# Gated-DeltaNet sample heads: stacked float32r state updates, state products spread among dense units, five state buffers, a head norm behind the third store

## What was changed

The eight update matmuls of a round (masked kd against u, float32) become two float32r matmuls of 512 columns over 96 rows: kd is held as three stacked copies of 32 rows (rounded, rounded, remainder) and u as rounded, remainder, rounded, masked by sequence on VectorE. For that, k is turned by ordinary matmuls, three for the samples and one for a prompt block, in place of one transpose, and gc and gd are made on 96 rows. The product of tmat and vb joins the accumulation of `deltas` in place of an own product and an add. From the second head on, two dense units are issued inside the eight state products. Five state buffers replace three. The head norm's go-ahead (`gate_free`) waits for the third store of a sample state, and the last store is awaited before `mixer_done`.

```diff
...
+        def stacked(n):
+
+            return slice(0, n if n == P else 3 * n)
+
+        def stacks(n):
+
+            return [slice(0, n)] if n == P else [slice(n * k, n * k + n) for k in range(3)]
...
-                 conv=3, head=8, hl=8, aba=4, gc=6, aprod=7, az=4, ascz=2, asco=6, assz=2, asso=3,
+                 conv=3, head=8, hl=8, aba=4, gc=6, aprod=7, az=4, ascz=2, asco=6, assz=3, asso=2,
...
-        OUT_SHIFT, OUT_C_STATES, OUT_C_SO8, OUT_A_ROWS, OUT_A_STATE = 1, 1, 3, 10, 11
+        OUT_SHIFT, OUT_C_STATES, OUT_C_SO8, OUT_A_ROWS, OUT_A_STATE, OUT_A_THIRD = 1, 1, 3, 10, 11, 12
...
+            worn = Map(m.at + 4 * NSEQ * P, y_a)
...
-                t["kdm"] = m("kdmA", [32, NSEQ, P])
-                t["zT"] = m("zTA", [P, 32])
+                for k in (3, 4):
+                    t["s0", k] = worn(f"s0A{k}", [P, NSEQ, P])
+                t["kdS"] = Map(y_at, y_a)("kdSA", [P, 6, P], F32R)
+                t["um"] = m("umA", [3 * 32, NSEQ, P], F32R)
+                t["zS"] = m("zSA", [P, 3, 32])
+                t["zh"] = m("zhA", [P, 32], F32R)
                 t["wr"] = m("wrA", [P, 6, 2 * 32])
...
-            load_state(pool, tA[1], 2, "A", state_in, 3)
+            load_state(pool, tA[1], 2, "A", state_in, 5)
+            pool.wait_ge(sem("A_decays_spent"), 2)
+            for h in (3, 4):
+                load_state(pool, tA[1], h, "A", state_in, 5)
             return sample_states(pool, e, stored, tA[1], 6, "A", state_in,
-                                 lambda h: o["gdn_s"][0, :, h].rearrange("b k v -> k b v"), 3)
+                                 lambda h: o["gdn_s"][0, :, h].rearrange("b k v -> k b v"), 5, 2)
...
                     load_state(pool, t, h + held, tag, src, held)
+                if h == told:
+                    pool.nop().then_inc(sem("copied_out"), 1)
...
-                pe.matmul(ps[0:n, 1, 0:6], m["ui"][:, :], t["g"][0:n, :], start=True, stop=True)
-                pe.matmul(ps[0:n, 1, 8:14], m["same"][:, :], t["g"][0:n, :], start=True, stop=True)
+                for rows in stacks(n):
+                    pe.matmul(ps[rows, 1, 0:6], m["ui"][:, :], t["g"][0:n, :], start=True, stop=True)
+                    pe.matmul(ps[rows, 1, 8:14], m["same"][:, :], t["g"][0:n, :], start=True, stop=True)
...
-                    mm = pe.transpose(cell(2, h, n, P), k_, ident[:, :])
+                    for rows in stacks(n):
+                        mm = pe.matmul(ps[rows, 4 + h // 4, h % 4 * P:h % 4 * P + P], k_, ident[:, :], start=True, stop=True)
...
-                        pe.matmul(ps[:, j, h * CL:(h + 1) * CL] if n == P else cell(0, h, P, n),
-                                  t["kb"][u, h, :], t["tt"][u, h, :], start=True, stop=True)
-                    for u in blocks(n):
+                        mm = pe.matmul(ps[:, j, h * CL:(h + 1) * CL] if n == P else cell(0, h, P, n),
+                                       t["kb"][u, h, :], t["tt"][u, h, :], start=True, stop=True)
+                    for u in blocks(n) if n == P else ():
                         mm = pe.matmul(ps[u, 2 + h // 4, h % 4 * P:h % 4 * P + P], t["tt"][u, h, :], t["vb"][u, h, :], start=True, stop=True)
                 e.mark(mm, "wz")
...
-                    def deltas(h):
-                        pe.wait_ge(sem(f"A_s0_{h % 3}"), 16 * (h // 3 + 1))
+                    def deltas(h, pauses):
+                        pe.matmul(pairs(ps[:, 4, 0:64])[:, :, 0, :], t["vb"][0:32, h, :], seqs(t["tt"][0:32, h, :]),
+                                  start=True, stop=False, skip_group_check=True)
+                        pe.wait_ge(sem(f"A_s0_{h % 5}"), 16 * (h // 5 + 1))
                         for k in range(NSEQ):
                             u = slice(2 * TS * k, 2 * TS * k + 2 * TS)
-                            mm = pe.matmul(ps[:, 4, u], t["s0", h % 3][:, k, :], t["wr"][:, h, u], start=True, stop=True)
+                            mm = pe.matmul(ps[:, 4, u], t["s0", h % 5][:, k, :], t["wr"][:, h, u], start=False, stop=k == NSEQ - 1,
+                                           skip_group_check=True)
+                            if pauses and k in (1, 4):
+                                weave(1)
                         e.mark(mm, "ss_z")
 
-                    deltas(0)
+                    deltas(0, False)
                     for h in range(6):
                         e.need("ss_zT_kept")
                         if h:
                             e.need("ss_s_kept")
-                        e.mark(pe.transpose(ps[0:32, 5, 0:P], t["zT"][:, :], ident[:, :]), "ss_zt")
+                        e.mark(pe.transpose(ps[0:96, 5, 0:P], t["zS"][:, :, :].rearrange("p c t -> p (c t)"), ident[:, :]), "ss_zt")
                         if h < 5:
-                            deltas(h + 1)
-                        weave(U["assz"])
+                            deltas(h + 1, True)
+                        weave(U["assz"] - (2 if h < 5 else 0))
                         e.need("ss_z_kept")
                         pe.matmul(ps[:, 5, 0:32], t["z"][0:32, h, :], t["dt"][0:32, h, :], start=True, stop=True)
-                        for k in range(NSEQ):
-                            mm = pe.matmul(psf[:, k * P:(k + 1) * P], t["kdm"][:, k, :], t["z"][0:32, h, :], start=True, stop=True)
+                        for k in range(2):
+                            mm = pe.matmul(ps[:, k, :].rearrange("p (b v) -> p b v", v=P), t["kdS"][0:96, h, :],
+                                           t["um"][:, 4 * k:4 * k + 4, :], start=True, stop=True)
...
-                e.link(dve.tensor_copy(R("gc"), ps[0:n, 1, 0:6]))
-                e.link(dve.tensor_tensor(R("gd"), ps[0:n, 1, 8:14], R("gc"), SUB))
+                rows = stacked(n)
+                e.link(dve.tensor_copy(t["gc"][rows, :], ps[rows, 1, 0:6]))
+                e.link(dve.tensor_tensor(t["gd"][rows, :], ps[rows, 1, 8:14], t["gc"][rows, :], SUB))
...
-                e.link(dve.tensor_tensor(t["kd"][0:n, :, :], region(2, n, P), bc(R("gd"), 2, P), MUL))
+                e.link(dve.tensor_tensor(t["kd"][rows, :, :], region(2, rows.stop, P), bc(t["gd"][rows, :], 2, P), MUL))
...
                     e.mark(dve.tensor_tensor(pairs3(t["wr"][:, :, :], 1), chunks(q_, TS), chunks(t["eg"][:, :, :], TS), MUL), "mats")
                     dve.nop().then_inc(sem("A_decays_spent"), 1)
+                    e.link(dve.tensor_copy(t["kdS"][rows, :, :], t["kd"][rows, :, :]))
+                    last = slice(64, 96)
+                    e.link(dve.tensor_tensor(t["kdS"][last, :, :], t["kd"][last, :, :], t["kdS"][last, :, :].bitcast(F32), SUB))
...
-                    e.link(dve.tensor_copy(pairs3(t["wr"][:, :, :], 0), chunks(w_, TS)))
-                e.mark(dve.tensor_copy(t["zb"][0:n, :, :], region(1, n, P)), "wz_kept")
+                    e.mark(dve.tensor_copy(pairs3(t["wr"][:, :, :], 0), chunks(w_, TS)), "wz_kept")
+                    dve.nop().then_inc(sem("A_decays_spent"), 1)
+                if n == P:
+                    e.mark(dve.tensor_copy(t["zb"][0:n, :, :], region(1, n, P)), "wz_kept")
...
-                    def masked(h):
-                        e.link(dve.tensor_tensor(t["kdm"][:, :, :], bc(t["kd"][0:32, h, :], 1, NSEQ), bc(seqmask, 2, P), MUL))
-
                     def deltas_out(h):
                         e.need("ss_z")
                         e.link(dve.tensor_copy(seqs(ybuf[:, YA + h, t0:t0 + n]), pairs(ps[:, 4, 0:64])[:, :, 1, :]))
-                        e.mark(dve.tensor_copy(seqs(t["zT"][:, :]), pairs(ps[:, 4, 0:64])[:, :, 0, :]), "ss_zT_kept")
-                        s0 = t["s0", h % 3][:, :, :]
+                        made = pairs(ps[:, 4, 0:64])[:, :, 0, :]
+                        e.link(dve.tensor_copy(seqs(t["zh"][:, :]), made))
+                        for k in (0, 2):
+                            e.link(dve.tensor_copy(seqs(t["zS"][:, k, :]), made))
+                        e.mark(dve.tensor_tensor(t["zS"][:, 1, :], t["zS"][:, 0, :], t["zh"][:, :].bitcast(F32), SUB), "ss_zT_kept")
+                        s0 = t["s0", h % 5][:, :, :]
                         e.link(dve.tensor_tensor(s0, s0, bc(t["pl"][:, h, :], 2, P), MUL))
 
-                    masked(0)
                     deltas_out(0)
                     for h in range(6):
                         e.need("ss_zt")
-                        e.mark(dve.tensor_tensor(t["z"][0:32, h, :], ps[0:32, 5, 0:P], t["zb"][0:32, h, :], ADD), "ss_z_kept")
+                        e.link(dve.tensor_tensor(t["um"][:, :, :], bc(ps[0:96, 5, 0:P], 1, NSEQ), bc(seqmask96, 2, P), MUL))
+                        e.mark(dve.tensor_copy(t["z"][0:32, h, :], ps[0:32, 5, 0:P]), "ss_z_kept")
                         if h < 5:
                             deltas_out(h + 1)
                         weave(U["assz"])
                         e.need("ss_os")
                         yy = ybuf[:, YA + h, t0:t0 + n]
                         e.mark(dve.tensor_tensor(yy, ps[:, 5, 0:32], yy, ADD), "ss_s_kept")
```

(24 more changed lines are left out.)

## What the kernel has to compute

```python
def step(s, xs):                       # per head and sequence; one chunk of 4 tokens for a sample
    u_b, wk, at, qd, kd, gl = xs       # u_b = tmat @ vb
    u = u_b - jnp.einsum('bhck,bhkv->bhcv', wk, s)
    o = jnp.einsum('bhck,bhkv->bhcv', qd, s) + jnp.einsum('bhij,bhjv->bhiv', at, u)
    s = gl[..., None, None] * s + jnp.einsum('bhck,bhcv->bhkv', kd, u)
    return s, o
...
y_a = (_head_rmsnorm(o_a, p['gdn_norm']) * jax.nn.silu(_heads(z_a.astype(f32), H_A))).reshape(bsz, t, BRANCH_W)
```

## Baseline

| | |
|---|---|
| time, median of 3 runs | 3130.69 us (3130.43 to 3139.31) |
| the profiled execution, its own time | 3140.34 us |
| its span in the profile | 3138.6 us |
| busy TensorE (matmul), VectorE, ScalarE, GpSimd | 97%, 53%, 38%, 4% |
| chain that ended last, by engine | PE 85%, DVE 7%, ACT 3%, issue 2%, DMA 1% |
| L2201, the masked copy of kd (VectorE, 32 x 1024), each | 1.21 us |
| L2224, the state sum (VectorE, 128 x 1024), each | 1.22 us |
| L762, one dense low part (VectorE, 128 x 1024), mean of one | 1.212 us |
| head norm's wait for GpSimd before L2236 (VectorE) | 1.19 us |

### One profiled run, no edit

How to read it: one execution, slowest core, us unless ns; L and a number is a source line. 1 busy time by engine, 2 the same in 40 slices (tenths; PEclk the granted TensorE clock), 3 DMA queues, 4 the chain that set the end, 5 groups by cost and what they waited for, 6 DMA issues and landing times.

```text
span 3138.6 us, 61378 instructions
## 1 busy us (share of the span) xinstructions
PE 3035.3 (97%) x24931; PEld 2947.3 (94%) x24931; DVE 1671.3 (53%) x2175; ACT 1182.9 (38%) x1584; POOL 111.6 (4%) x178
## 2 busy tenths in 40 slices
PE   8999999999999999999989999998999999999998
PEld 7999999999999989889888998888989999999998
DVE  5455445444454756557765546467455454455544
ACT  4333333333332633222363224345353333333333
POOL 1000000000200000001100001011000000000001
PEclk9999999999999999999999989999999999999999
DMA  5655555555454533234562336367546555555553
GB/s 166 168 166 161 172 155 168 167 169 167 143 154 147 163 108 105 85 100 137 179 177 84 95 114 190 118 214 268 166 132 167 168 169 167 157 161 167 169 169 115
DMA packets 598890, 482.49 MB, mean 154 GB/s; under 512 B 29010, under 2 KB 543549, under 8 KB 598365
## 3 DMA queue, kind: packets, MB, share of 16 engines
q1 hardware_dynamic: 575760, 428.45, 46.7%
q0 software_dynamic: 8592, 33.16, 3.5%
q10 hardware_dynamic: 14368, 18.43, 1.7%
HBM read 451.82 MB, written 28.10 MB: 153 GB/s over the span
## 4 chain that ended last, share of the span: by engine, by line
PE 85%; DVE 7%; ACT 3%; issue 2%; DMA 1%; ACTq 0%; DVEq 0%; SPq 0%; POOLq 0%
PE ps L395 25%; PE ps L397 24%; PE ps L396 24%; PE ps L1138 2%; DVE lo L762 2%; ACT hi L562 1%; PE ps L1133 1%; PE ps L554 0%; DMA raw<-in_w_branch 0%; DVE cvA L2102 0%; PE ps L1999 0%; PE ps L1984 0%; PE ps L1919 0%; DMA out_gdn_s<-s0A 0%; PE ps L1335 0%
## 5 line engine op out<-in xcount | busy, mean ns | idle before, releaser
L395 PE MATMUL ps<-xh,hi 128*128 128x288 f32 x4800 | 1453.0, 303 | 34.1 <-DVE lo L762 9.6
L396 PE MATMUL ps<-xl,hi 128*128 128x288 f32 x4800 | 1428.6, 298 | 0.0
L397 PE MATMUL ps<-xh,lo 128*128 128x288 f32 x4800 | 1427.9, 297 | 0.0
L762 DVE TENSOR_TENSOR lo<-raw,hi 128x1024 fp32r<-128x1024 f32 (+1 forms) x820 | 974.4, 1212 | 528.6 <-ACT hi L562 521.9
L562 ACT ACTIVATE hi<-raw 128x1024 fp32r<-128x1024 f32 (+1 forms) x820 | 832.2, 1042 | 828.4 <-PE ps L397 768.0
L395 PEld LDWEIGHTS ps<-xh,hi 128*128 128x128 f32 x4800 | 914.5, 191 | 55.3 <-issue 14.7
L396 PEld LDWEIGHTS ps<-xl,hi 128*128 128x128 f32 x4800 | 914.3, 190 | 1.1
L397 PEld LDWEIGHTS ps<-xh,lo 128*128 128x128 f32 x4800 | 914.4, 191 | 0.0
L397 PE MATMUL ps<-hidh,lo 128*128 128x288 f32 x1376 | 405.6, 295 | 0.0
L396 PE MATMUL ps<-hidl,hi 128*128 128x288 f32 x1376 | 405.1, 294 | 0.0
L395 PE MATMUL ps<-hidh,hi 128*128 128x288 f32 x1376 | 404.9, 294 | 0.0
(11 more groups left out here) (696 smaller groups left out, 1992.1 us busy)
## 6 DMA issues: line engine op xcount, KB each, us to landing
raw<-in_w_ff_up SPq DMA_DIRECT2D x688, 256.0 KB, 4.2
raw<-in_w_in SPq DMA_DIRECT2D x448, 256.0 KB, 3.0
raw<-in_w_ff_down SPq DMA_DIRECT2D x344, 256.0 KB, 3.5
raw<-in_w_out SPq DMA_DIRECT2D x64, 256.0 KB, 3.1
raw<-in_w_branch SPq DMA_DIRECT2D x48, 256.0 KB, 3.5
gatesD<-kept ACTq DMA_DIRECT2D x24, 288.0 KB, 3.7
gates<-gatesD POOLq DMA_DIRECT2D x8, 864.0 KB, 8.1
raw<-in_w_branch SPq DMA_DIRECT2D x48, 128.0 KB, 4.0
```

The costliest lines, as they stand in the source:

```text
L395: pe.matmul(out, w, rh, start=start, stop=False)
L396: pe.matmul(out, w, rl, start=False, stop=False)
L397: return pe.matmul(out, wl, rh, start=False, stop=stop)
L762: dve.tensor_tensor(lo[:, q, 0:wide], raw[:, q, 0:wide], hi[:, q, 0:wide].bitcast(F32), SUB).then_inc(lo_ready[q], 1)
```

## Timing with the edit

The edit hardly moved the run time (-0.19%).

| | before | changed |
|---|---|---|
| median, us | 3135.76 (22 runs, 3130.12 to 3144.43) | 3126.68 (22 runs, 3121.49 to 3152.11) |
| mean of the same runs, us | 3135.80 | 3129.82 |
| ratio | | 0.9981 (95% interval 0.9972 to 0.9990) |

A forecast was written before the change was run, and what follows sets the result against it. TensorE was taken to bound the rounds; 11.2 (updates) + 5 (clock) + 1.4 + 1.3 (waits) - 5.8 (turning k) - 1 (new waits) = 12.1 us off 3130.69 gave 3118.5 us, range 3108 to 3129 us.

The forecast's parts named there:

- the clock, from which 5 us were to come: Rounds of many small matmuls: 9.9 us lost to the lowered clock; state products spread among dense units should regain 5 us.
- TensorE bounds the stretch: Rounds: TensorE busy 54.57 of 56 us, dense units fixed, so time given back shortens the whole nearly one for one.
- The float32 updates of the states: State updates: 96 records, 14.1 us, replaced by twelve float32r matmuls of 512 columns, 2.9 us; 11.2 us saved.
- Turning k by ordinary matmuls: Turn of k: 30 more records for samples, 12 for prompt blocks, at 0.137 us each; 5.8 us added.
- The waits for a state: State buffers: five buffers remove the 1.4 us wait for a state.
- the squares of the head norm: Head norm: the earlier go-ahead removes most of the 1.7 us wait for its squares, say 1.3 us.
- New waits: Between turn and update: VectorE's masked product of u, covered by three dense units; 1 us allowed for new waits.
- the forecast without the clock: Updates 11.2, state waits 1.4 and head norm 1.3 us saved, less 5.8 for turning k and 1 for new waits.
- The base: Whole kernel before: 3130.69 us, from which the forecast subtracted its summed gain of 12.1 us.

## Looking back

### Why the prediction was wrong

**The main cause of the measured outcome.** The cheaper work was worth more than forecast, and the clock, from which 5 us were to come, took some 2 us instead. TensorE's clock falls in the rounds of the sample heads, before and after, and what matters is how soon it comes back. A dense unit here is six matmuls of 288 columns that don't depend on the rounds. The kernel before kept three units in a row behind each update of the states; the change leaves two there and spreads the others among the state products. 28 of 34 runs of the changed kernel average 3127.6 us at a clock of 0.9827, that of the kernel before (0.9825 over 40 runs); the other six average 3147.4 us at 0.975 and raise the mean by 3.5 us. The one of these six that has a trace was at half clock for 65 us. The deal by itself moves the time, as the kernel before shows: with units spread and two left in a row it went from 3136.65 to 3150.32 us, and with the same spreading and three in a row it took 3136.44 us (kernel before beside it: 3137.29 us). In the changed kernel the evidence is weaker: with three in a row again, ahead of the update or behind it, none of 14 runs was above 3140 us, which chance alone would give in 7 of 100 cases if 6 of 34 is the rate. With every unit of the changed kernel alone all ten runs took 3136 to 3147 us (median 3141.10 us), though in the one that was traced the 37 us at half clock came in three falls. Three in a row are no guarantee either: 5 of 62 runs of the kernel before took 3144 to 3150 us.

How a round looks when the clock doesn't come back, TensorE's timeline of the changed kernel in the execution of 3152.11 us:

```profile
1889.21 1.22 PE L2024 MATMUL ps<-umA,kdSA 96*128 96x512 f32 x2
1890.23 0.44 PE L395 MATMUL ps<-xh,hi 128*128 128x288 f32 x1
1890.47 0.44 PE L396 MATMUL ps<-xl,hi 128*128 128x288 f32 x1
...
1893.11 0.41 PE L2017 MATMUL ps<-ident,zSA 128*96 128x128 f32 x1
1893.46 0.63 PE L2001 MATMUL ps<-ttAs,vbAs 32*128 32x32 f32 x2
1894.02 1.02 PE L2006 MATMUL ps<-wrA,s0A 128*128 128x8 f32 x4
1894.89 0.59 PE L395 MATMUL ps<-xh,hi 128*128 128x288 f32 x1
...
1896.48 1.28 PE L2006 MATMUL ps<-wrA,s0A 128*128 128x8 f32 x6
```

A dense matmul starts 0.24 us after the one before it here, where it took 0.13 us at the upper level. The two units behind the update last 2.9 us (1890.23 to 1893.11), and then the small matmuls begin again. The ordinary execution (3125.74 us) has the very same stretch, and there the clock comes back in its last matmul (0.35 us in place of 0.44):

```profile
1873.10 1.22 PE L2024 MATMUL ps<-umA,kdSA 96*128 96x512 f32 x2
1874.12 0.44 PE L395 MATMUL ps<-xh,hi 128*128 128x288 f32 x1
...
1876.76 0.35 PE L397 MATMUL ps<-xh,lo 128*128 128x288 f32 x1
1876.95 0.27 PE L2017 MATMUL ps<-ident,zSA 128*96 128x128 f32 x1
```

In the kernel before, the update ended at 1877.8 us at the lower level and three units ran up to the next transpose (L1992), 4.4 us; the clock came back in the last of them:

```profile
1874.13 3.76 PE L1999 MATMUL ps<-zAs,kdmA 32*128 32x128 f32 x16
...
1881.59 0.44 PE L395 MATMUL ps<-xh,hi 128*128 128x288 f32 x1
1881.83 0.40 PE L396 MATMUL ps<-xl,hi 128*128 128x288 f32 x1
1882.07 0.29 PE L397 MATMUL ps<-xh,lo 128*128 128x288 f32 x1
1882.20 0.27 PE L1992 MATMUL ps<-ident,zTA 128*32 128x128 f32 x1
1882.31 1.85 PE L1984 MATMUL ps<-wrA,s0A 128*128 128x8 f32 x16
```

Why two units are enough in one execution and not in another is open. The traces show only that the same program does both. That a longer dense stretch brings the clock back sooner is an inference from the times; the traces don't set a length. A later fall of the kernel before, from 1902.5 us, was over at 1905.8 us behind two units, and in the changed kernel with every unit alone the clock came back three times among single units.

**Step by step.**

- TensorE bounds the stretch, so that time given back there shortens the whole: this held. From the transpose of the samples' gates to the head norm the traced execution of the kernel before took 103.2 us, an ordinary execution of the changed kernel 90.5 us:

```profile
1828.50:1931.70 103.20, 99.15 (x703) 92.60 (x702) 58.96 (x90) 27.22 (x41) 8.90 (x10) 0.88 0.51 147
1828.60:1919.10 90.50, 86.56 (x656) 80.53 (x655) 62.62 (x109) 26.02 (x36) 8.88 (x10) 0.92 0.53 156
```

- The float32 updates of the states, 14.1 us, were to become 2.9 us as float32r: they took 4.9 us, so 9.2 us were saved and not 11.2. From the start of the two 512-column matmuls to the next matmul it is 0.57 us at the upper level (0.47 by scaling the 0.13 us of 288 columns), and 1.02 us in the round at the lower. Of the 0.57 us, 0.34 lie between the two starts and 0.23 behind the second.
- Turning k by ordinary matmuls was to cost 5.8 us, at 0.137 us a record. This was mis-sized. The 36 records of the samples take 2.2 us, 61 ns each, where six transposes took 1.7 us; the two prompt blocks went from 3.9 to 5.9 us, 246 ns a record. So 2.5 us in all by busy time. The three copies of a head go to three groups of 32 output partitions, and their six records lie over each other in the timeline. The Trainium skill says in "TensorE: Matmul & The Clock Gate", Part 3 (Packing small matmuls), that matmuls at different tile positions run concurrently in the same array, and that the partition where the output starts sets the column position. The trace agrees, with 61 ns a record of 32 output partitions against 246 ns of 128. Shorter weight loads (109 ns for 32 columns, up to 190 ns for 128) may be part of it; no run parts the two. By starts, the samples' heads even follow each other faster than with one transpose each, every 0.35 us in place of 0.46 us. The kernel before, then the ordinary execution of the changed kernel:

```profile
1840.81 0.28 PE L1943 MATMUL ps<-ident,proj 128*32 128x128 f32 x1
...
1841.27 0.28 PE L1943 MATMUL ps<-ident,proj 128*32 128x128 f32 x1
```

```profile
1839.25 0.30 PE L1963 MATMUL ps<-ident,proj 128*32 128x128 f32 x2
1839.31 0.39 PE L1963 MATMUL ps<-ident,proj 128*32 128x128 f32 x4
...
1839.60 0.30 PE L1963 MATMUL ps<-ident,proj 128*32 128x128 f32 x2
```

- The waits for a state (1.4 us) and for the squares of the head norm (1.7 to 0.4 us) went as forecast. New waits were put at 1 us and came to about 3.3 us: 2.6 us ahead of the transpose that gives u, where there were 0.6; 1.6 us ahead of the next mixer, where there were 0.8, so part of the head norm's gain was handed on; and 0.5 us in the solve (L1146).
- By these terms the work got cheaper by 9.2 + 1.4 + 1.3 - 2.5 - 3.3 = 6.1 us, where the forecast without the clock had 7.1 us. Runs at the same clock over the whole span say 8.6 us: 9 runs of the kernel before at 0.985 average 3132.4 us and 3 of the changed kernel 3123.7; at 0.982 it is 3138.4 (8 runs) and 3129.4 (5); over the five levels from 0.981 to 0.985 the gap is 5.5 to 10.5 us, with a mean of 8.6 us. Of the 2.5 us between the two, the starts above put down 1.2 us: the samples' turns of k saved 0.7 us (6 x 0.11), where the busy times charge them 0.5. The rest is not put down to a line.
- The clock was to give back 5 us of 9.9. This is the step that failed. The mean clock over the span is 0.9825 in 40 runs of the kernel before and 0.9814 in 34 of the changed one; in the changed kernel 0.001 is worth 2.1 us (3132.2 us at 0.981, 3123.7 at 0.985), so the clock took back 2.3 us. 8.6 - 2.3 = 6.3 us, where the means of these 74 runs lie 6.0 us apart. These runs come from several groups, so the split is good to a microsecond or two. The forecast took it that fewer small matmuls in a row keep the clock from falling; it didn't ask what dense stretch is left to bring it back. It also took the 9.9 us from one traced execution of 3140.34 us, at a clock of 0.981, and subtracted from a median of 3130.69 us, so part of them was probably not in that base: 9 runs of the kernel before at 0.985 average 3132.4 us. Against that trace an ordinary execution of the changed kernel does win about 5 us of clock in the stretch shown above (0.12 x 103.2 = 12.4 us lost before, 0.08 x 90.5 = 7.2 us after); over all runs nothing of it is left.
- The base was also low: the three runs that the forecast started from had a median of 3130.69 us, and 22 runs of the same kernel have 3135.76 us. So 5.1 of the 8.2 us between the forecast of 3118.5 us and the measured 3126.68 us come from the base, and the gain of the medians, 9.1 us, is 3.1 us short. The means lie 6.0 us apart, 6.2 us short: on them the three long falls among these 22 runs weigh.

### What to carry to other kernels

When small matmuls are woven into dense work, breaking up the small ones is not all that counts; the dense stretch that is left behind them counts too. Of two kernels that differ in nothing but the deal of the same dense units, three ahead of each update and two behind it or two and three, the first took 14 us more (3150.32 and 3136.44 us). Try keeping the longest dense stretch of each round whole, and see in the granted clock of several executions, not one, what it does. When forecasting from a clock loss, take it from the executions that the base time comes from. A change of a few microseconds needs some twenty runs when the same program takes 3121 to 3152 us.

### What the runs showed of the hardware

TensorE's clock stood at its lower level for 65 us while the engine was busy all the time (15.00 of 15.00 us in three rows in a row), so a full busy share doesn't show that the clock is up. One program on one core took 3121 to 3152 us; its clock over the span, 0.973 to 0.985, goes with the time. Three float32 products of 32 output rows each, for different groups of partitions, leave six records of 61 ns, 0.37 us in all, where one product of 128 output rows left two of 246 ns. With them in place of one transpose per head, the heads followed each other every 0.35 us and not every 0.46 us.
